# Two FFNs of a float32 block: the gated tile's high part cast on ScalarE, modulation units redistributed

**Profiler page.** How to read it: one execution, slowest core, us unless ns; L and a number is a source line. 1 busy time by engine, 2 the same in 40 slices (tenths; PEclk the granted TensorE clock), 3 DMA queues, 4 the chain that set the end, 5 groups by cost and what they waited for, 6 DMA issues and landing times.

```text
span 2107.5 us, 33925 instructions
## 1 busy us (share of the span) xinstructions
PE 2009.1 (95%) x14347; PEld 1722.8 (82%) x14347; DVE 1505.1 (71%) x1978; ACT 742.7 (35%) x1075; POOL 250.0 (12%) x286
## 2 busy tenths in 40 slices
PE   8999988887999999999999999999999999989998
PEld 7888985554887888887698878888898998868998
DVE  6887553334789899946679889997973884666564
ACT  6554421111412121244642122123352652464343
POOL 1000002321111111400121011131000004011000
PEclk9999999999999999999999999999999999999999
DMA  9656769999665765532026576562323434315674
GB/s 282 214 170 206 249 256 390 413 408 404 201 187 178 217 197 177 182 109 77 21 82 208 166 223 206 184 188 74 108 82 109 121 99 132 124 48 159 179 195 123
DMA packets 384132, 387.30 MB, mean 184 GB/s; under 512 B 18041, under 2 KB 351342, under 8 KB 371566
## 3 DMA queue, kind: packets, MB, share of 16 engines
q1 hardware_dynamic: 355438, 304.31, 44.8%
q0 software_dynamic: 27952, 79.77, 11.3%
q10 hardware_dynamic: 592, 1.05, 0.1%
HBM read 430.68 MB, written 1.05 MB: 205 GB/s over the span
## 4 chain that ended last, share of the span: by engine, by line
PE 74%; DVE 14%; DMA 8%; ACT 2%; issue 1%; POOL 1%; SPq 0%; DVEq 0%; POOLq 0%; ACTq 0%
PE B L2382 21%; PE B L2383 21%; PE B L2384 21%; DMA WB<-in_w 5%; PE B L2842 2%; DVE MACC L1070 2%; DVE R L993 2%; DMA MADW<-in_ada_w 1%; PE B L3274 1%; DVE HF L1376 1%; DVE LO L982 1%; PE B L2877 1%; PE B L3248 1%; PE B L3259 1%; DMA W<-in_w 1%
## 5 line engine op out<-in xcount | busy, mean ns | idle before, releaser
L1070 DVE SCALAR_TENSOR_TENSOR MACC<-MADW,CS,MACC 128x1024 f32<-128x1024 f32 x224 | 288.9, 1331 | 11.9 <-DMA MADW<-in_ada_w 7.4
L2382 PE MATMUL B<-hH,HI 128*128 128x512 f32 x720 | 282.0, 392 | 2.9 <-DVE LO L982 2.9
L2384 PE MATMUL B<-hH,LO 128*128 128x512 f32 x720 | 280.3, 389 | 0.0
L2383 PE MATMUL B<-hL,HI 128*128 128x512 f32 x720 | 280.1, 389 | 0.0
L1854 ACT ACTIVATE HI<-RAW 128x2048 fp32r<-128x2048 f32 (+3 forms) x95 | 149.0, 1569 | 188.6 <-PE B L2384 153.7
L982 DVE TENSOR_TENSOR LO<-RAW,HI 128x2048 fp32r<-128x2048 f32 (+3 forms) x95 | 176.2, 1855 | 27.8 <-ACT HI L1854 25.6
L2152 ACT ACTIVATE T<-B 128x512 f32<-128x512 f32 (+1 forms) x71 | 37.8, 532 | 431.5 <-PE B L2384 431.4
L2382 PE MATMUL B<-aH,HI 128*128 128x512 f32 x462 | 180.6, 391 | 2.9 <-DVE LO L982 2.9
L2383 PE MATMUL B<-aL,HI 128*128 128x512 f32 x462 | 179.8, 389 | 0.0
L2384 PE MATMUL B<-aH,LO 128*128 128x512 f32 x462 | 179.8, 389 | 0.0
L2382 PEld LDWEIGHTS B<-hH,HI 128*128 128x128 f32 x720 | 135.1, 188 | 31.5 <-DVE LO L982 3.2
(11 more groups left out here) (612 smaller groups left out, 5593.7 us busy)
## 6 DMA issues: line engine op xcount, KB each, us to landing
MADW<-in_ada_w POOLq DMA_DIRECT2D x128, 512.0 KB, 3.9
RAW<-in_ffn_w_gu SPq DMA_DIRECT2D x86, 512.0 KB, 5.3
W<-in_w SPq DMA_DIRECT2D x31, 1024.0 KB, 10.6
WB<-in_w SPq DMA_DIRECT2D x28, 1024.0 KB, 11.7
WA<-in_w SPq DMA_DIRECT2D x17, 1024.0 KB, 10.3
RAW1R<-in_ffn_w_gu SPq DMA_DIRECT2D x30, 512.0 KB, 5.1
RAW<-in_ffn_w_down SPq DMA_DIRECT2D x36, 384.0 KB, 3.6
RAW2R<-in_ffn_w_gu SPq DMA_DIRECT2D x26, 512.0 KB, 5.1
```

The source lines that it names most:

```text
L1070: ins = V.scalar_tensor_tensor(MACC[:, v, :], MADW[n % 2][:], c, MACC[:, v, :], ALU.mult, ALU.add)
L2382: mm(o, wh, xh, start=first, stop=False, **more)
L2383: mm(o, wh, xl, start=False, stop=False, **more)
L2384: return mm(o, wl, xh, start=False, stop=last, **more)
```

**Old kernel.**

| what | value |
| --- | --- |
| median of three runs | 2109.01 us (2107.37 to 2114.9) |
| profiled execution, its time and its span | 2109.25 us, 2107.5 us |
| busy: PE, DVE, ACT, POOL | 2009.1, 1505.1, 742.7, 250.0 us |
| chain that ended last: PE, DVE, DMA, ACT | 74%, 14%, 8%, 2% |
| low parts of weights, L982 DVE | x95, 176.2 us, mean 1855 ns |
| high parts of weights, L1854 ACT | x95, 149.0 us, mean 1569 ns |
| Silu, L2152 ACT, 128x512 | x71, 37.8 us, mean 532 ns |
| unit's multiply-add, L1070 DVE, 128x1024 | x224, 288.9 us, mean 1331 ns |
| transposition L1075, reduction L1076, DVE | mean 2311 and 2286 ns |
| gated multiply, starts of two neighbours | 744.63 and 755.51 us |

**Reference program.**

```python
def swiglu(h, w_gu, w_down):
    g, u = jnp.split(h @ w_gu, 2, axis=-1)
    return (jax.nn.silu(g) * u) @ w_down

mx = jnp.split(jax.nn.silu(c) @ ada_w[layer] + ada_b[layer], N_MOD, axis=-1)
mc = jnp.split((jax.nn.silu(c_ctx) @ ada_w[layer] + ada_b[layer])[None, :], N_MOD, axis=-1)
x = x + 0.5 * mx[2][:, None] * swiglu(modulate(rms_norm(x), mx[0], mx[1]), ffn1_w_gu[layer], ffn1_w_down[layer])
```

**Change tried.** ScalarE casts the gated tile to `aH` right behind its Silu, once VectorE has multiplied it; VectorE only subtracts for `aL`, one tile later, behind the next weight chunk's low part. The units are distributed anew: 23 and 26 beside the gate and up tiles of the two halves instead of 20 and 24, 9 and 6 beside the down tiles instead of 13 and 7. In the third FFN (`seven`) the low part of the next chunk comes ahead of the blend, but for the tile ahead of the seven-product part, where it comes behind.

```diff
-EIGHT_UNITS = in_turn(([0] + [2] * 10 + [1, 1, 2, 1, 2, 1, 2, 1, 2], [2, 2, 2, 3, 2, 2, 2, 3, 2, 2, 2] + [0, 1, 1, 2, 1, 2]))
+EIGHT_UNITS = in_turn(([0, 2, 2, 2, 3, 2, 2, 2, 3, 2, 3] + [1] * 9, [2, 3, 2, 2, 3, 2, 2, 3, 2, 3, 2] + [0, 1, 1, 2, 2]))
...
 # VectorE, ffn
+                def low_hidden(j):
+
+                    got("hid_high")
+                    V.tensor_tensor(aL[:, j, :n], T[2 + j % 2][:, :n], aH[:, j, :n].bitcast(F32), ALU.subtract)\
+                        .then_inc(E["hid_ready"], 1)
+
                 for half in range(2):
                     seven = f == SEVEN_F
                     normal = SEVEN_FROM[half] if seven else FT_HALF
                     for j in range(normal):
-                        if seven and 1 <= j < 5:
+                        if seven and j == normal - 1:
                             blend(j - 1)
-                        if seven and j == normal - 1:
                             low_quarters(weight_sums(half, normal))
                         elif j > 0 or half > 0:
                             prep(FFN_CHUNKS[j + 1])
+                        if seven and 1 <= j < normal - 1:
+                            blend(j - 1)
+                        if j > 0:
+                            low_hidden(j - 1)
                         if planned(f, TURN_AT, half, j) is not None:
                             mod_read(planned(f, TURN_AT, half, j))
                         for n_unit in unit_list(f, half, j):
...
                         products()
                         got("silu_ready")
                         V.tensor_tensor(up[:, :n], B[2 * (j % 2) + 1][:, :n], gate[:, :n], ALU.mult).then_inc(E["gated"], 1)
-                        got("gated")
-                        split(aH[:, j, :n], aL[:, j, :n], up[:, :n], "hid_ready")
+                        t.next("gated")
+                    if normal:
+                        low_hidden(normal - 1)
...
 # ScalarE, ffn
                         t.next("gated")
                         A.activation(T[j % 2][:, :n], B[2 * (j % 2)][:, :n], ACT.Silu).then_inc(E["silu_ready"], 1)
+                        act.wait_ge(E["gated"], t.at("gated"))
+                        A.activation(aH[:, j, :n], T[2 + j % 2][:, :n], ACT.Copy).then_inc(E["hid_high"], 1)
                         last_use = t.use()
```

**Outcome.** Change in run time: +5.2%.

| | median, us | ratio to before, 95% interval |
| --- | --- | --- |
| before, same comparison | 2108.19 | |
| after | 2218.64 (2215.9 to 2224.4) | 1.052 (1.0498 to 1.0542) |

The change costs 110 us. The profiled execution of after has a span of 2218.6 us; TensorE is busy for 2036.4 us (2009.1 before), VectorE for 1473.6 (1505.1), ScalarE for 776.4 (742.7).

A forecast was written before the change was run, and what follows sets the result against it. VectorE, idled by ScalarE's order, was to exceed TensorE's 10.88 us per gate and up tile in two FFNs: 90 us lost, plus 3 and 10, less 7, put at 2203 us, range 2165 to 2228.

The forecast's parts named there:

- VectorE idles about 2.5 us in every gate and up tile: First two FFNs: after each gated multiply VectorE waits about 2.5 us for ScalarE's cast and 1.91 us high part.
- the slack of a whole tile: Strongest counter-case: low parts wanted a tile later; if that swallows VectorE's idle time, 2102 us; no chance of its own.
- The size per FFN: First two FFNs: each half loses 16 to 26 us, about 45 per FFN and 90 for two.
- The sum: VectorE's gate and up time, first two FFNs: 6.1 us per tile plus 2.5 per unit, plus 4.6 per reduction.
- The loads of a third unit: Waits for a third unit's weights in one tile may add some 10 us.
- the waits of 1.4 and 2.0 us in the down tiles: TensorE's waits for low parts in down tiles, 7 us in both first FFNs, may go.
- The last FFN: The narrow last FFN is just at balance and may add 3 us.

**Why the prediction was right, and where it fell short.**

**The main cause.** The prediction was that the kernel gets slower, because ScalarE, which executes its instructions in order, now waits for the gated tile and casts it before it makes the next weight chunk's high part, so that VectorE idles about 2.5 us in every gate and up tile. The trace after shows that idle at 2.50 us, and VectorE's wait for high parts of weights rose from 25.6 to 131.9 us in all. The order on ScalarE is the main cause: with the high part put ahead of that wait, and nothing else altered, the changed kernel took 2138.4 us instead of 2218.6, and 79 of the 110 us over the kernel before were gone. The second cause is the new unit table: with the order put right and the unit table of before as well, it took 2111.5 us, 0.14% over the kernel before. The Trainium skill ("PSUM — Partial Sum Buffer", Engine vs sequencer instructions) says that the queues of ScalarE, VectorE and GpSimd are strictly first in, first out; the traces agree, with the high part starting 0.54 us behind the cast (756.68 and 757.22) where it had been made in mid-tile.

**That the slack of a whole tile would not save it** was right. A low part is wanted one tile after it is made, and that slack is spent once. From then on TensorE moves at VectorE's pace: in the first FFN it waited 43.6 us for low parts after, 3.4 before.

**The size per FFN, forecast at about 45 us,** was too small: the first two FFNs lost 55.2 and 54.5 us. The sum held only TensorE's waits, and of these it was near: 40 us more in each (43.6 less 3.4 in the first). What it left out is the clock: behind the longer waits the matmuls ran at a lower one, and TensorE's busy time rose by 14.9 and 14.7 us for the same matmuls. The sum itself is uneven: 6.1 us per tile, 2.5 per unit and 4.6 per reduction make 127.7 us for ten tiles of the first half, where it had 125, and 134.8 for ten of the second, where it had 132. Against ten tiles of 10.88 us these are 18.9 and 26.0 us over, which is the 45.

**The loads of a third unit, forecast at some 10 us,** were sized about right where they were expected. VectorE's wait for units' weights rose by 19.5 us, from 7.4 to 26.9: 7.8 us of that beside gate and up tiles, and 11.6 beside down tiles, which the forecast had not named. How much of it reached TensorE is not shown.

**That the waits of 1.4 and 2.0 us in the down tiles may go, worth 7 us,** failed. In the down tiles of the first FFN TensorE waited 24.1 us for low parts after, 3.4 before. Part of this is left over from the gate and up tiles: with the cast moved and the unit table of before it still waited 9.5 us there. The larger part came with the new unit table. The kernel before with this table alone took 2149.6 us, 43 us more, in the first FFN with all of TensorE's waits for low parts in down tiles. There one reduction now falls into the shortened first tile, behind three units in the tile before, and the last four units fall into two neighbouring tiles, where GpSimd issues the second load of each pair only behind its squares. With the order on ScalarE put right these two places still held TensorE for 4.8 and 8.5 us in the first FFN, and the new table made the difference between 2111.5 and 2138.4 us.

**The two causes cost more together than apart.** Moving the cast with the units as before cost 60 us, the new table alone 43, and both 110; in the first two FFNs alone, by the profiled executions, 55, 39 and 110. So the 110 us can't be divided between them. That each takes from the same spare time of VectorE, and from the same tile of slack, is the likely reason; no run here shows it by itself.

**The last FFN, forecast at 3 us more,** added 0.6, which is within the 199.3 to 200.2 us that it took over the six kernels profiled. The third added 3.3, which the sum had not named. It did so in every kernel with the cast on ScalarE, each with one wait of TensorE of 3.2 us whose cause the profile does not show.

**The total** of 2203 us, with 2165 to 2228 as the range, was 16 us under the measured 2218.6. Its terms made 96 us of waits (90 for two FFNs, 3 for the last, 10 for loads, less 7), which on 2109 gives 2205 and not 2203, and nothing for the clock; measured were 83 us more of TensorE's waits for low parts (89.1 against 5.8) and 27 us more of busy time. Two errors of opposite sign stood in a total that was nearly met, so its closeness is in part luck.

**What to carry to other kernels.**

When an operation moves to an engine with time to spare, look at what stands behind it in that engine's order: a cast of 0.63 us on ScalarE, which is busy for a third of the span, cost VectorE 2.5 us per tile, because a wait moved with it. Put work that needs nothing new (the next chunk's cast) ahead of the wait, not behind it. And before work is moved from one stage to another, write down the owner's time per tile in both against the pace of the limiting engine, with the loads that feed it and the engine that issues them.

**What the runs showed of the hardware.**

A wait of TensorE costs more than its length. Granted clock in stretches of 2 us of the kernel after, around one wait of 5.04 us (us, busy of PE, PEld, DVE, ACT, POOL, granted clock, DMA share, GB/s):

```profile
602.00:604.00 2.00, 1.34 (x14) 0.76 (x12) 1.54 (x3) 0.42 (x1) 0.53 (x1) 1.00 0.00 0
604.00:606.00 2.00, 0.00 (x0) 0.00 (x0) 0.00 (x0) 2.00 (x3) 0.00 (x0) 1.00 0.75 214
606.00:608.00 2.00, 0.00 (x0) 0.00 (x0) 1.96 (x1) 0.49 (x2) 0.00 (x0) 0.56 1.07 378
608.00:610.00 2.00, 1.61 (x4) 1.34 (x5) 2.00 (x3) 0.00 (x0) 0.00 (x0) 0.50 0.73 195
610.00:612.00 2.00, 2.00 (x7) 1.54 (x6) 1.90 (x3) 0.00 (x0) 0.38 (x1) 0.50 0.03 8
612.00:614.00 2.00, 2.00 (x8) 1.64 (x7) 2.00 (x3) 0.00 (x0) 0.15 (x1) 0.73 0.53 158
614.00:616.00 2.00, 2.00 (x11) 1.65 (x10) 0.51 (x1) 1.46 (x2) 0.53 (x1) 1.00 0.49 150
```

and matmuls of the same shape behind it, from TensorE's timeline:

```profile
609.40 0.63 PE L2396 MATMUL B<-hH,LO 128*128 128x512 f32 x1
609.83 0.63 PE L2394 MATMUL B<-hH,HI 128*128 128x512 f32 x1
...
613.87 0.39 PE L2396 MATMUL B<-hH,LO 128*128 128x512 f32 x1
614.10 0.39 PE L2394 MATMUL B<-hH,HI 128*128 128x512 f32 x1
```

TensorE sat idle, the granted clock fell to 0.50, the level of 1.2 GHz, and matmuls started 0.43 us apart at first and 0.23 us apart when it was back at 1.00, the level of 2.4 GHz. Eleven matmuls ran before that (608.38 to 613.18), about 2.3 us more than at the full clock (4.80 less 11 x 0.227). The Trainium skill ("TensorE: Matmul & The Clock Gate", Wait — 56ns, not 53.3ns?) gives 426.7 and 215.7 ns from start to start for 512 columns at the two levels; the first agrees, and at the full clock this kernel's matmuls stand about 227 ns apart, so the measured number was used.

A unit's two multiply-adds took 2.48 us alone and 4.29 us while GpSimd squared a tile, in the run with the order on ScalarE put right (from 865.51 us on, the squares from 864.15 to 868.72); both read SBUF. The Trainium skill ("SBUF — State Buffer", SBUF: two separate sides) says that a VectorE operation with two SBUF inputs and a GpSimd operation that reads SBUF contend for a shared pair of ports; the trace agrees in that the pair of multiply-adds was 1.8 us longer.
